# GpSimd's weight sums with a semaphore for each of two loads, its queue used in the heads, and a new order of work in a head

## The chip, the cores and the metric

The kernel runs on one core of one Trainium2 chip. The metric is device time in microseconds (us) of one execution. TensorE does the matrix products, ScalarE (ACT) and VectorE (DVE) the elementwise work, GpSimd (POOL) a little arithmetic, and DMA transfers are issued by SyncE (SP), ScalarE and GpSimd, each in the order of its own program.

## What is computed

One layer of a hybrid encoder over two sequences, of 512 and 256 tokens ("prompt" and "sample"; 768 in all), all in float32:

```
h = rmsnorm(x, pre_norm_g);  proj = h @ w_in                      # 2048 -> 13376 columns
q, k, v, z_attn, z_ssm, xbc, dt = split(proj)                     # 16 heads of 128
attention: softmax over three dilated windows (one additive bias table per head), times silu(z_attn), rmsnorm
ssd:       conv(5)+silu on xbc, Mamba-2 scan in both directions in chunks of 128 tokens, times silu(z_ssm), rmsnorm
mix = concat(attn, ssd) @ w_out;  y = x + rmsnorm(mix)
```

## The kernel before

**Precision.** Every product of the big matrices is made of three matmuls on rounded parts: an operand is rounded to a "hi" part by ScalarE, VectorE subtracts to get the "lo" part, and TensorE adds hi*hi, hi*lo and lo*hi. So a chunk of weights goes DMA, ScalarE (`w_hi`), VectorE (`w_lo`), TensorE.

**Stages.** (1) 0 to 257 us: norms, transposes, first projections. (2) 257 to 1284 us: 34 pairs of column blocks of the input projection, by a scheme of seven products per pair with sums of weights and of activations (TensorE line L1111, VectorE L2399, L2403, L2408). (3) 1284 to 1996 us: the 16 heads. (4) from 1996 us: the output projection with the same seven products (L1273) and the last norms.

**GpSimd in stage 2.** The output projection needs sums of four blocks of `w_out`. GpSimd forms them ahead, in 48 turns of 256 columns, into the DRAM tensor `t_scr`. A turn has four parts: the first two buffers a, b (`first`, two sets that alternate: `stage` and `sq_c` in the rows), the third part d (`w_raw` in the rows) and the fourth part e (`loc_ssum` in the rows); d and e exist once. It does a+=b, stores a, b+=d, d+=a, stores b and d, e+=d, stores e (adds at L502, stores at L508, loads at L485). The loads of d and e count on one semaphore, and their stores on one. After the last turn GpSimd carries the rows of the convolution for heads 1 to 15 (L545 to L551): it loads a head's row, VectorE convolves it between the chunks of a pair (L2481, first in pair 19), ScalarE applies silu (L1705), GpSimd stores it.

**A head.** Each head consumes six chunks of streamed weights (for q, k and the last gates), in twelve half chunks of 12 matmuls (`stream_halves`, L975), that fill TensorE between the steps of the head: scores (L995, L1003), turning (transposing) the probabilities of the prompt (L1013) and of the sample (L1023), attention times v (L1032, L1038), turning x (L1051) and v (L1062), the scan across chunks (L1079) and within chunks (L1090). The sample's turns write PSUM bank 4, which the first of the prompt's four turned banks also used, so they wait until VectorE has made the first `pT_lo` (L2293; semaphore `pt_lo_done`). Attention waits for all four `pT_lo`.

**Order of the engines around it.** Every engine runs its own hand-written list `head(a)`. In ScalarE's, `exp_of_scores` does the six exponentials (L1555, L1559), `load_behind_scores` issues loads and a store, `stream_hi` rounds weights, `q_rounded` rounds q. For an odd head number q comes by DMA through `raw_qk` (L1569, L1579), for an even one from PSUM (L1357). ScalarE's queue also carries the decays (L1496, 1536 KB), the factors `er` (L1500), the matrices `cb` (L1504, one load for four heads), the gates, v, x, the bias strip and the stores of both results of a head to `u_scr` (L1537, L1541). VectorE may write the next head's scores into `probs` only after `oT`, which lies there, is stored (`ua_stored`).

Of the kernel before, what the change touches and what calls it, by code (L numbers as in the profile page):

```python
# [24 lines left out]
P = 128  # L25
# [156 lines left out]
def encoder(nc, x_prompt, x_sample, pre_g, w_in, rel_table, attn_g, conv_w, conv_b, dtb_f, dtb_b,  # L182
# [7 lines left out]
    with ctx:  # L190
# [255 lines left out]
        xc_in, XC_IN = sum_d_in, 32 * SUM_TURNS  # L446
        xc_silu, XC_SILU = bc_silu, 2 * SSM_GROUPS
        xc_out, XC_OUT = sum_d_out, 32 * SUM_TURNS
# [28 lines left out]
        def _(pool):  # L477
# [35 lines left out]
            load_second(0)  # L513
            load_first(1)
            for n in range(SUM_TURNS):
# [4 lines left out]
                pool.wait_ge(sum_d_in, 32 * n + 32)  # L520
# [13 lines left out]
            pool.wait_ge(sum_d_out, 32 * SUM_TURNS)  # L534
# [6 lines left out]
            for h in range(1, HEADS):  # L541
# [9 lines left out]
                pool.dma_start(rows[:, SEQ:T], tap_b[:, P + 6:P + 6 + DEC_SEQ]).then_inc(xc_out, 16)  # L551

# [238 lines left out]
        def _(pe):  # L791
# [274 lines left out]
            def across_chunks(a):  # L1066
                pe.wait_ge(o_out, 2 * a + 2)
                pe.wait_ge(xsc_done, a + 1)
                pe.wait_ge(cb_in, 16 * (a // 4) + 16)
# [100 lines left out]
            def head(a):  # L1170
# [153 lines left out]
        def _(act):  # L1324
# [170 lines left out]
            def load_decays(a):  # L1495
# [3 lines left out]
                for h in range(2):  # L1499
                    act.dma_start(er[64 * h:64 * h + 64, :].rearrange("p (d n) -> p d n", d=2)[:, :, P:T],  # L1500
                                  er_scr.rearrange("(d h) t -> d (h t)", d=2)[:, (2 * a + h) * T + P:(2 * a + h + 1) * T]
                                  .partition_broadcast(64)).then_inc(er_in, 16)
                if a % 4 == 0:
                    act.dma_start(cb, cb_scr[a // 4 * P:(a // 4 + 1) * P, :]).then_inc(cb_in, 16)  # L1504
# [30 lines left out]
            def store_att(a):  # L1535
                act.wait_ge(att_gated, a + 1)
                act.dma_start(u_scr[a * P:(a + 1) * P, :], oT).then_inc(ua_stored, 16)  # L1537

            def store_y(a):
                act.wait_ge(y_gated, a + 1)  # L1540
                act.dma_start(u_scr[(a + HEADS) * P:(a + HEADS + 1) * P, :], x_of(a)).then_inc(ys_stored, 16)  # L1541

            def load_head(a):

                act.wait_ge(diag_ready, 2 * a)
                act.wait_ge(off_read, 2 * a)
                store_att(a - 1)
                load_decays(a)
                if a < LAST:
                    load_zx(za, ZX_ZA, a, za_in)  # L1550

            def exp_of_scores(a):
                act.wait_ge(negmax, 2 * a + 1)
                for t in range(PCH):
                    nc.scalar.activation(probs[:, t * SEQ:(t + 1) * SEQ], probs[:, t * SEQ:(t + 1) * SEQ], ACT.Exp,  # L1555
                                         bias=nmx[:, t:t + 1], accum_out=lsum[:, t:t + 1]).then_inc(probs_exp, 1)
                act.wait_ge(negmax, 2 * a + 2)
# [6 lines left out]
            def load_behind_scores(a):  # L1564
                if a < LAST:
                    load_strip(a + 1)
                    if a % 2 == 0:
                        act.wait_ge(sscores_ready, a + 1)
                        act.dma_start(raw_qk[:, T:2 * T], zx_scr[(ZX_Q + a + 1) * P:(ZX_Q + a + 2) * P, :]  # L1569
                                      ).then_inc(q0_in, 16)  # L1570
                if a > 0:
                    store_y(a - 1)
                    if a < LAST:
# [17 lines left out]
            def probs_rounded(a):  # L1591
                for b in range(PCH):
                    act.wait_ge(pt_ready, 4 * a + b + 1)
                    nc.scalar.activation(pT_hi[:, b * SEQ:(b + 1) * SEQ], ps[:, 4 + b, :], ACT.Copy
                                         ).then_inc(pt_out, 1)
                act.wait_ge(pts_ready, a + 1)
# [162 lines left out]
            act.dma_start(raw_qk[:, T:2 * T], zx_scr[ZX_Q * P:(ZX_Q + 1) * P, :]).then_inc(q0_in, 16)  # L1759
# [1091 lines left out]
```

## Time and profile before

| what | value |
| --- | --- |
| time, median of 3 | 2496.55 us (2493.51 to 2496.97) |
| the profiled execution | 2497.7 us, span 2495.9 us |
| TensorE busy | 2407.0 us, 96% |
| VectorE / ScalarE / GpSimd busy | 1788.7 / 994.3 / 433.3 us |
| granted TensorE clock, mean | 0.986 |

The profile gives the busy time of each engine, the waits of each with the instruction that ended them, timelines, and the time from the issue of a DMA to its landing. A busy TensorE with few waits means that the end is set by TensorE's own work plus those waits.

### The profile page before, as it was taken

The page shows a single profiled execution, that of the slowest core. Times are in us where ns is not written, and L with a number is a line of the kernel's source. Part 1 is how long each engine was busy: PE and PEld are TensorE (multiplying, and loading weights), DVE is VectorE, ACT ScalarE, POOL GpSimd, SP SyncE. Part 2 cuts the span into 40 slices and gives each one's busy share as a digit, 9 for nine tenths or more (in the row PEclk, how much of TensorE's full clock was granted, in tenths as well). Part 3 has the DMA queues.
Part 4 walks back from the last instruction along what each step waited for, and adds up shares of the span by engine and source line. Part 5 has one row for each costly group of instructions (what it writes and reads, how often), then busy time and mean ns, then how long its engine had stood idle before and what let it go on. Part 6 is the DMA issues. An engine that isn't in the chain of part 4 may idle for free. (4 is left out here: it accounts for less than half of the span.)

```text
span 2495.9 us, 36371 instructions
## 1 busy us (share of the span) xinstructions
PE 2407.0 (96%) x13604; PEld 2285.6 (92%) x13604; DVE 1788.7 (72%) x2563; ACT 994.3 (40%) x1664; POOL 433.3 (17%) x673
## 2 busy tenths in 40 slices
PE   7999999999999599999998998999999999999998
PEld 7999999999999599999998998989989978888887
DVE  5676766666666477777757887878778868778867
ACT  5333333333333133333334545454554533333332
POOL 0000366666666411111100000000000000000000
PEclk9999999999999799999999999999999999999999
DMA  5235466565666443344465464554556434454544
GB/s 168 68 113 178 128 199 185 185 184 178 194 192 190 127 124 118 118 120 133 126 223 168 156 210 152 186 184 156 184 174 197 141 137 158 141 174 125 175 156 167
DMA packets 323017, 398.81 MB, mean 160 GB/s; under 512 B 22822, under 2 KB 238310, under 8 KB 319959
## 3 DMA queue, kind: packets, MB, share of 16 engines
q1 hardware_dynamic: 266103, 225.20, 29.7%
q10 hardware_dynamic: 34048, 109.96, 12.7%
q0 software_dynamic: 22752, 62.19, 7.9%
q8 instruction: 65, 1.06, 0.2%
q14 instruction: 49, 0.40, 0.1%
HBM read 309.02 MB, written 95.59 MB: 162 GB/s over the span
## 5 line engine op out<-in xcount | busy, mean ns | idle before, releaser
L1111 PE MATMUL ps<-h_lo,w_hi 128*128 128x384 f32 x1088 | 366.0, 336 | 0.0
L1111 PE MATMUL ps<-h_hi,w_hi 128*128 128x384 f32 x1088 | 365.5, 336 | 0.0
L1111 PE MATMUL ps<-h_hi,w_lo 128*128 128x384 f32 x1088 | 364.8, 335 | 0.0
L2399 DVE TENSOR_TENSOR w_lo<-raw_qk,w_hi 128x512 fp32r<-128x512 f32 x272 | 205.9, 758 | 153.7 <-ACT w_hi L1657 152.6
L1111 PE MATMUL ps<-t_hi,w_hi 128*128 128x384 f32 x816 | 276.6, 339 | 26.4 <-DVE w_lo L2399 26.4
L1111 PE MATMUL ps<-t_hi,w_lo 128*128 128x384 f32 x816 | 276.8, 339 | 0.0
L1111 PE MATMUL ps<-t_lo,w_hi 128*128 128x384 f32 x816 | 275.0, 337 | 0.0
L1657 ACT ACTIVATE w_hi<-raw_qk 128x512 fp32r<-128x512 f32 x272 | 171.2, 630 | 245.1 <-PE ps L1111 245.1
L975 PE MATMUL ps<-h_hi,w_hi 128*128 128x384 f32 x768 | 205.4, 348 | 1.2 <-DVE w_lo L1998 1.2
L1111 PEld LDWEIGHTS ps<-h_lo,w_hi 128*128 128x128 f32 x1088 | 205.1, 189 | 0.0
L1111 PEld LDWEIGHTS ps<-h_hi,w_hi 128*128 128x128 f32 x1088 | 204.5, 188 | 0.0
L1111 PEld LDWEIGHTS ps<-h_hi,w_lo 128*128 128x128 f32 x1088 | 204.4, 188 | 0.0
L975 PE MATMUL ps<-h_hi,w_lo 128*128 128x384 f32 x768 | 198.7, 340 | 0.0
L975 PE MATMUL ps<-h_lo,w_hi 128*128 128x384 f32 x768 | 198.6, 340 | 0.0
L1111 PEld LDWEIGHTS ps<-t_hi,w_hi 128*128 128x128 f32 x816 | 153.7, 188 | 26.7 <-DVE w_lo L2399 26.7
L2399 DVE TENSOR_TENSOR w_lo<-stage,w_hi 128x512 fp32r<-128x512 f32 x136 | 101.6, 749 | 74.5 <-ACT w_hi L1657 74.3
L1111 PEld LDWEIGHTS ps<-t_hi,w_lo 128*128 128x128 f32 x816 | 153.9, 189 | 0.0
L1111 PEld LDWEIGHTS ps<-t_lo,w_hi 128*128 128x128 f32 x816 | 153.1, 188 | 0.0
L2706 DVE TENSOR_TENSOR stage<-stage,ps 128x512 f32<-128x512 f32 x144 | 97.1, 685 | 71.7 <-PE ps L1273 70.8
L1657 ACT ACTIVATE w_hi<-stage 128x512 fp32r<-128x512 f32 x136 | 85.6, 630 | 151.5 <-PE ps L1111 112.3
L1273 PE MATMUL ps<-h_hi 128*128 128x512 f32 x372 | 145.2, 390 | 0.0
L1273 PE MATMUL ps<-h_lo,h_hi 128*128 128x512 f32 x372 | 144.8, 389 | 0.0
(365 smaller groups left out, 5324.1 us busy)
## 6 DMA issues: line engine op xcount, KB each, us to landing
raw_qk<-in_w_in SPq DMA_DIRECT2D x102, 512.0 KB, 4.3
w_raw<-in_w_in SPq DMA_DIRECT2D x144, 256.0 KB, 3.9
stage<-loc_scr ACTq DMA_DIRECT2D x16, 1536.0 KB, 9.6
stage<-t_scr SPq DMA_DIRECT2D x48, 512.0 KB, 3.8
stage<-zx_scr ACTq DMA_DIRECT2D x61, 384.0 KB, 6.1
stage<-in_w_out SPq DMA_DIRECT2D x36, 512.0 KB, 3.7
stage<-in_w_in SPq DMA_DIRECT2D x34, 512.0 KB, 4.2
zx_scr<-w_raw SPq DMA_DIRECT2D x34, 384.0 KB, 3.3
```

The source lines that it names most:

```text
L975: last = nc.tensor.matmul(ps[:, 2 * parity + b, 0:HALF_T], w, h[:, k * T + b * HALF_T:k * T + (b + 1) * HALF_T], start=(c == 0 and kk == 0 ...
L1111: ins = nc.tensor.matmul(ps[:, bank, 0:HALF_T], w, h(k), start=(start and kk == 0 and q == 0), stop=(last and kk == KC - 1 and q == 2), sk ...
L1273: last = nc.tensor.matmul(ps[:, bank, :], m, w, skip_group_check=True, start=(k == 0 and q == 0 and (p == 0 or not chained)), stop=(k == G ...
L1657: nc.scalar.activation(w_hi[:, n_slot(n, pp), :], src, ACT.Copy).then_inc(w_hi_done, 1)
L2399: nc.vector.tensor_tensor(w_lo[:, n_slot(n, pp), :], src, w_hi[:, n_slot(n, pp), :].bitcast(f32), ALU.subtract).then_inc(w_lo_done, 1)
L2706: ins = nc.vector.tensor_tensor(acc[:, o:o + NBW], acc[:, o:o + NBW], ps[:, bank, :], ALU.subtract if turned else ALU.add)
```

## The change

The line numbers of the changed kernel are higher by 3 to 55. Line L485 before is L488 after, L1023 is L1078, L1594 is L1631.

1. **Sums.** `load_second` becomes `load_third` and `load_fourth`, with a semaphore each for load and store. The third part's load waits only for the third part's store. The fourth part is loaded after a turn's first store, and waited for only ahead of the last add.
2. **GpSimd's queue in the heads.** Both stores to `u_scr`, and the loads of `er`, `cb` and of q by DMA, go from ScalarE's list to a list on GpSimd, each with the wait for its buffer.
3. **The sample's turns** stand one half chunk later in TensorE's list.
4. **New order** in the lists of ScalarE and VectorE for a head.

```
-            def load_second(n):
+            def load_third(n):
                 step, k, c = turns[n]
                 if n:
-                    pool.wait_ge(sum_d_out, 32 * n)
+                    pool.wait_ge(sum_d_out, 16 * n)
                 load(second[0], BLOCK_GROUPS[step][1], k, HALF_N + c, sum_d_in)
-                load(second[1], BLOCK_GROUPS[step][1], k, c, sum_d_in)
+            def load_fourth(n):
+                step, k, c = turns[n]
+                if n:
+                    pool.wait_ge(sum_e_out, 16 * n)
+                load(second[1], BLOCK_GROUPS[step][1], k, c, sum_e_in)
...
                 add(a, b)
                 store(a, n, 0, sum_a_out[n % 2])
-                pool.wait_ge(sum_d_in, 32 * n + 32)
+                load_fourth(n)
+                pool.wait_ge(sum_d_in, 16 * n + 16)
                 add(b, d)
                 add(d, a)
                 store(b, n, 1, sum_a_out[n % 2])
                 store(d, n, 2, sum_d_out)
+                pool.wait_ge(sum_e_in, 16 * n + 16)
                 add(e, d)
-                store(e, n, 3, sum_d_out)
+                store(e, n, 3, sum_e_out)
                 if n + 2 < SUM_TURNS:
                     load_first(n + 2)
                 if n + 1 < SUM_TURNS:
-                    load_second(n + 1)
+                    load_third(n + 1)
...
+            def store_att(a):
+                pool.wait_ge(att_gated, a + 1)
+                pool.dma_start(u_scr[a * P:(a + 1) * P, :], oT).then_inc(ua_stored, 16)
+
+            def store_y(a):
+                pool.wait_ge(y_gated, a + 1)
+                pool.dma_start(u_scr[(a + HEADS) * P:(a + HEADS + 1) * P, :], x_of(a)).then_inc(ys_stored, 16)
+
+            def load_er(a):
+                if a > 0:
+                    pool.wait_ge(off_read, 2 * a)
...
+            def load_cb(g):
+                if g > 0:
+                    pool.wait_ge(wmat_done, 4 * g)
...
+            def load_q(i):
+                if i > 0:
+                    pool.wait_ge(sscores_ready, i)
...
+            pool.wait_ge(pads, 3)
+            load_q(0)
+            load_er(0)
+            load_cb(0)
+            for a in range(HEADS):
+                if a > 0:
+                    store_att(a - 1)
+                    load_er(a)
+                    store_y(a - 1)
+                if a % 4 == 0 and a > 0:
+                    pool.wait_ge(sscores_ready, a + 1)
+                    load_cb(a // 4)
+                if a % 2 == 0:
+                    load_q(a + 1)
+            store_att(LAST)
+            store_y(LAST)
...
                 turn_probs(a)
+                stream_halves(a, 7, 1)
                 turn_probs_of_sample(a)
-                stream_halves(a, 7, 1)
                 attend(a)
... (ScalarE)
                 exp_of_scores(a)
-                load_behind_scores(a)
                 stream_hi(m)
-                q_rounded(i)
                 stream_hi(m + 1)
                 stream_hi(m + 2)
+                if i % 2 == 0:
+                    q_rounded(i)
+                exp_of_sample(a)
+                load_behind_scores(a)
                 probs_rounded(a)
+                sample_rounded(a)
...
+                attended_sample(a)
+                x_turned(a)
+                stream_hi(m + 3)
                 attended(a)
+                v_rounded(i)
+                squared(a)
                 if i % 2:
                     k_rounded(i)
-                x_turned(a)
-                attended_sample(a)
-                squared(a)
-                stream_hi(m + 3)
-                v_rounded(i)
                 stream_hi(m + 4)
                 silu_of_gates(a)
+                if i % 2:
+                    q_rounded(i)
... (VectorE)
                 probs_lo(a)
+                if i % 2 == 0 and a < LAST:
+                    q_lo_of(i)
                 stream_lo(m)
+                sample_lo(a)
                 stream_lo(m + 1)
+                stream_lo(m + 2)
                 weighted_decays(a)
                 scaled_x(a)
-                weights_in_chunks()
...
                 v_lo_of(i)
+                square_added(a)
+                weights_in_chunks()
+                stream_lo(m + 3)
...
+                across_read(a)
                 stream_lo(m + 4)
                 attention_gated(a)
-                across_read(a)
-                square_added(a)
```

One turn of GpSimd's sums, as the program lists it (each row is an instruction or a run of equal ones). Before:

```order
L485 DMA sq_c<-in_w_out 128x256 x2
L485 DMA w_raw<-in_w_out 128x256
L485 DMA loc_ssum<-in_w_out 128x256
L502 TENSOR_TENSOR stage<-stage 128x256
L508 DMA t_scr<-stage 128x256
L502 TENSOR_TENSOR stage<-stage,w_raw 128x256
L502 TENSOR_TENSOR w_raw<-w_raw,stage 128x256
L508 DMA t_scr<-stage 128x256
L508 DMA t_scr<-w_raw 128x256
L502 TENSOR_TENSOR loc_ssum<-loc_ssum,w_raw 128x256
L508 DMA t_scr<-loc_ssum 128x256
```

And now:

```order
L488 DMA sq_c<-in_w_out 128x256 x2
L488 DMA w_raw<-in_w_out 128x256
L510 TENSOR_TENSOR stage<-stage 128x256
L516 DMA t_scr<-stage 128x256
L488 DMA loc_ssum<-in_w_out 128x256
L510 TENSOR_TENSOR stage<-stage,w_raw 128x256
L510 TENSOR_TENSOR w_raw<-w_raw,stage 128x256
L516 DMA t_scr<-stage 128x256
L516 DMA t_scr<-w_raw 128x256
```

The load of the fourth part has moved behind the first add and store, and the rest of the turn stands as it stood.

TensorE around the sample's turns in a head (L1023 before). Before:

```order
L1013 MATMUL ps<-sq_c,stage 128x128 x16
L1023 MATMUL ps<-sq_c,stage 128x128 x4
L975 MATMUL ps<-h_hi,w_hi 128x384 x2
L975 MATMUL ps<-h_lo,w_hi 128x384 x2
L975 MATMUL ps<-h_hi,w_lo 128x384 x2
```

And now (L1030 is the stream, L1078 the sample's turns, L1087 attention):

```order
L1030 MATMUL ps<-h_hi,w_hi 128x384 x2
L1030 MATMUL ps<-h_lo,w_hi 128x384 x2
L1030 MATMUL ps<-h_hi,w_lo 128x384 x2
L1078 MATMUL ps<-sq_c,stage 128x128 x4
L1087 MATMUL ps<-pT_hi,v_hi 128x512
```

The 12 stream matmuls of a half chunk now stand ahead of the sample's turns, and attention follows the turns at once.

ScalarE in a head whose next head has its q by DMA, from the exponentials to the rounding of the turned probabilities (`pT_hi`). Before (head 4; the loads of the decays, `er` and `cb` stand just ahead of it):

```order
L1555 ACTIVATE stage,cur<-stage,cur 128x512 x4
L1559 ACTIVATE stage,cur<-stage,cur 128x256 x2
L1508 DMA stage<-strip_scr 128x896
L1569 DMA raw_qk<-zx_scr 128x768
L1541 DMA u_scr<-stage 128x768
L1511 DMA stage<-zx_scr 128x768
L1344 ACTIVATE w_hi<-w_raw 128x512
L1579 ACTIVATE q_hi<-raw_qk 128x768
L1344 ACTIVATE w_hi<-w_raw 128x512 x2
L1594 ACTIVATE pT_hi<-ps 128x512 x4
L1597 ACTIVATE pTs_hi<-ps 128x512
```

And now, a head of the same kind:

```order
L1551 DMA stage<-loc_scr 128x2x1536
L1560 DMA stage<-zx_scr 128x768
L1595 ACT_TABLE_LOAD
L1595 ACTIVATE stage,cur<-stage,cur 128x512 x4
L1399 ACTIVATE w_hi<-w_raw 128x512 x3
L1601 ACTIVATE stage,cur<-stage,cur 128x256 x2
L1557 DMA stage<-strip_scr 128x896
L1560 DMA stage<-zx_scr 128x768
L1631 ACTIVATE pT_hi<-ps 128x512 x4
```

The rounding of q, with its wait for a DMA, has left the place ahead of `pT_hi`, and so have the loads of `er`, `cb` and q and the two stores.

## Rows read from the trace of the kernel before

**Rows 1.** The page's first part: busy us (share of the span) xinstructions.
```profile
PE 2407.0 (96%) x13604; PEld 2285.6 (92%) x13604; DVE 1788.7 (72%) x2563; ACT 994.3 (40%) x1664; POOL 433.3 (17%) x673
```

**Rows 2.** Waits of TensorE: us in total, times, longest us.
```profile
PE ps L1023 <- DVE pT_lo L2293: 36.7, 16, 7.1
...
PE ps L1111 <- DVE w_lo L2399: 26.4, 1, 26.4
...
PE ps L1306 <- DVE h_lo L2594: 2.0, 1, 2.0
...
PE ps L975 <- DVE w_lo L1998: 1.2, 1, 1.2
```

**Rows 3.** Timeline of VectorE, then TensorE, near 850: start us, us, what, [idle before <-releaser].
```profile
818.86 0.68 DVE L2399 TENSOR_TENSOR w_lo<-stage,w_hi 128x512 fp32r<-128x512 f32 x1
...
850.27 0.68 DVE L2481 TENSOR_SCALAR ps<-sq_c,conv_cols,vec_cols 128x384 f32<-128x384 f32 x1 [30.73 <-DMA stage<-zx_scr]
...
852.18 0.69 PE L1111 MATMUL ps<-t_hi,w_hi 128*128 128x384 f32 x1 [26.37 <-DVE w_lo L2399]
```

**Rows 4.** Stretches of 20 us: PE, PEld, DVE, ACT, POOL busy, PEclk, DMA share, GB/s.
```profile
780.00:800.00 20.00, 20.00 (x117) 20.00 (x116) 14.62 (x15) 7.63 (x14) 15.97 (x21) 1.00 0.47 147
...
840.00:860.00 20.00, 7.82 (x32) 7.82 (x33) 9.73 (x17) 1.64 (x3) 5.45 (x12) 0.57 0.17 50
```

**Rows 5.** Waits of GpSimd from 289 to 846 us: in total, times, longest.
```profile
POOL sq_c L502 <- DMA loc_ssum<-in_w_out: 36.6, 23, 3.1
...
POOL w_raw L485 <- DMA t_scr<-loc_ssum: 34.0, 34, 2.7
...
POOL stage L502 <- DMA loc_ssum<-in_w_out: 33.3, 24, 2.8
```

**Rows 6.** Timeline of GpSimd, one turn of the sums.
```profile
555.42 0.56 POOL L508 DMA_DIRECT2D t_scr<-loc_ssum  x1 [0.45 <-POOL loc_ssum L502]
...
557.76 0.54 POOL L485 DMA_DIRECT2D w_raw<-in_w_out  x1 [0.71 <-DMA t_scr<-loc_ssum]
...
558.36 0.54 POOL L485 DMA_DIRECT2D loc_ssum<-in_w_out  x1
...
559.96 0.56 POOL L508 DMA_DIRECT2D t_scr<-sq_c  x1 [0.31 <-POOL sq_c L502]
...
561.03 0.73 POOL L502 TENSOR_TENSOR sq_c<-sq_c,w_raw 128x256 f32<-128x256 f32 x1 [0.51 <-DMA loc_ssum<-in_w_out]
```

**Rows 7.** GpSimd's loads (L485) from 300 to 840 us: us from issue to landing.
```profile
DMA to landing us min/median/max: 2.5/3.1/5.3
```

**Rows 8.** Timeline of TensorE: sample's turns of heads 0, 6, 7 and 15.
```profile
1330.52 1.08 PE L1023 MATMUL ps<-sq_c,stage 128*128 128x128 f32 x4 [7.14 <-DVE pT_lo L2293]
...
1590.30 0.63 PE L1023 MATMUL ps<-sq_c,stage 128*128 128x128 f32 x4 [1.38 <-DVE pT_lo L2293]
...
1631.65 0.63 PE L1023 MATMUL ps<-sq_c,stage 128*128 128x128 f32 x4 [0.87 <-DVE pT_lo L2293]
...
1979.75 0.63 PE L1023 MATMUL ps<-sq_c,stage 128*128 128x128 f32 x4 [0.87 <-DVE pT_lo L2293]
```

**Rows 9.** Timelines of head 4: ScalarE's rounding of q, VectorE's pT_lo.
```profile
1500.61 0.84 ACT L1579 ACTIVATE q_hi<-raw_qk 128x768 fp32r<-128x768 f32 x1 [8.19 <-DMA raw_qk<-zx_scr]
...
1503.08 2.48 DVE L2293 TENSOR_TENSOR pT_lo<-ps,pT_hi 128x512 fp32r<-128x512 f32 x4 [4.81 <-ACT pT_hi L1594]
```

**Rows 10.** Timeline of VectorE, head 7: decays, sample normalised, pT_lo.
```profile
1622.80 3.36 DVE L2089 TENSOR_TENSOR stage<-stage,loc_ssum 128x3072 f32<-128x3072 f32 x1 [1.00 <-DMA stage<-loc_scr]
...
1629.73 0.62 DVE L2284 TENSOR_SCALAR stage<-stage,cur 128x256 f32<-128x256 f32 x2
...
1630.81 2.48 DVE L2293 TENSOR_TENSOR pT_lo<-ps,pT_hi 128x512 fp32r<-128x512 f32 x4 [0.46 <-PE ps L1013]
```

**Rows 11.** Loads of the decays (L1496), 1560 to 1640 us: issue to landing.
```profile
DMA to landing us min/median/max: 9.5/9.7/10.0
```

**Rows 12.** DMA issues by line: engine, count, KB each, median us to landing.
```profile
u_scr<-stage ACTq DMA_DIRECT2D x32, 384.0 KB, 4.9
```

More of the change, by code:

```diff
@@ L444, in encoder @@
         r_stored, R_STORED = hot_in, 48
-        xc_in, XC_IN = sum_d_in, 32 * SUM_TURNS
+        xc_in, XC_IN = sum_d_in, 16 * SUM_TURNS
         xc_silu, XC_SILU = bc_silu, 2 * SSM_GROUPS
-        xc_out, XC_OUT = sum_d_out, 32 * SUM_TURNS
+        xc_out, XC_OUT = sum_d_out, 16 * SUM_TURNS
+        sum_e_in, ER_IN = er_in, 16 * SUM_TURNS
+        sum_e_out, CB_IN = cb_in, 16 * SUM_TURNS
         XS_IN = 32
@@ L512, in _ @@
             load_first(0)
-            load_second(0)
+            load_third(0)
             load_first(1)
@@ L551, in _ @@
                 pool.dma_start(rows[:, SEQ:T], tap_b[:, P + 6:P + 6 + DEC_SEQ]).then_inc(xc_out, 16)
+            def store_att(a):
[7 more added lines that the diff above has]
+                    pool.wait_ge(off_read, 2 * a)
+                for h in range(2):
+                    pool.dma_start(er[64 * h:64 * h + 64, :].rearrange("p (d n) -> p d n", d=2)[:, :, P:T],
+                                   er_scr.rearrange("(d h) t -> d (h t)", d=2)[:, (2 * a + h) * T + P:(2 * a + h + 1) * T]
+                                   .partition_broadcast(64)).then_inc(er_in, 16)
+            def load_cb(g):
+                if g > 0:
+                    pool.wait_ge(wmat_done, 4 * g)
+                pool.dma_start(cb, cb_scr[g * P:(g + 1) * P, :]).then_inc(cb_in, 16)
+            def load_q(i):
+                if i > 0:
+                    pool.wait_ge(sscores_ready, i)
+                pool.dma_start(raw_qk[:, T:2 * T], zx_scr[(ZX_Q + i) * P:(ZX_Q + i + 1) * P, :]).then_inc(q0_in, 16)
+            pool.wait_ge(pads, 3)
[14 more added lines that the diff above has]
+            store_y(LAST)
         @block.sync
@@ L1068, in across_chunks @@
                 pe.wait_ge(xsc_done, a + 1)
-                pe.wait_ge(cb_in, 16 * (a // 4) + 16)
+                pe.wait_ge(cb_in, CB_IN + 16 * (a // 4) + 16)
                 if a < LAST:
@@ L1498, in load_decays @@
                               .partition_broadcast(P)).then_inc(decay_in, 16)
[L1499 to L1504, printed above, removed]
             def load_strip(i):
@@ L1533, in square_first @@
                 nc.scalar.activation(usq_first[(k + 1) % 2], u_first[k], ACT.Square).then_inc(usq_done, 1)
[L1535 to L1541, printed above, removed]
             def load_head(a):
                 act.wait_ge(diag_ready, 2 * a)
-                act.wait_ge(off_read, 2 * a)
-                store_att(a - 1)
                 load_decays(a)
                 if a < LAST:
+                    act.wait_ge(att_gated, a)
                     load_zx(za, ZX_ZA, a, za_in)
@@ L1566, in load_behind_scores @@
                     load_strip(a + 1)
[L1567 to L1573, printed above, removed]
+                    if a > 0:
+                        act.wait_ge(y_gated, a)
                         load_zx(zs, ZX_ZS, a, zs_in)
@@ L1595, in probs_rounded, with sample_rounded @@
                                          ).then_inc(pt_out, 1)
+            def sample_rounded(a):
                 act.wait_ge(pts_ready, a + 1)
@@ L1829, in _ @@
             exp_of_scores(LAST)
-            load_behind_scores(LAST)
             stream_hi(STREAM_CHUNKS - 2)
             stream_hi(STREAM_CHUNKS - 1)
+            exp_of_sample(LAST)
             probs_rounded(LAST)
+            sample_rounded(LAST)
             exp_of_decays(LAST)
@@ L2294, in probs_lo, with sample_lo @@
                                             ).then_inc(pt_lo_done, 1)
+            def sample_lo(a):
                 dve.wait_ge(pts_out, a + 1)
```

20 lines of the change are left out of this document (8 added, 12 removed).

## Prediction

> **What bounds the kernel now.** I read the page's first part first: TensorE is busy for 2407.0 us [rows 1]. What is left is small, so the next view is TensorE's waits: 36.7 us in 16 waits ahead of the sample's turns (L1023) for `pT_lo`, one wait of 26.4 us in the pairs (L1111), 2.0 us at the first part of the output projection (L1306) and 1.2 us at the entry to the heads [rows 2]. The reader should see that two places hold nearly all of it, and that the change touches both. It removes no matmul, so it can bring back only waits, and the clock that is lost behind them.
>
> **The long wait.** VectorE stands for 30.73 us at its first convolution step (L2481), until a load by GpSimd lands; everything behind it, the `w_lo` of the pair too, is late, and TensorE waits 26.37 of these [rows 3]. GpSimd issues that load only after its 48 turns of sums. So the turns must end 26.4 us earlier to free TensorE and 30.7 us earlier to free VectorE. The clock adds to this: at full clock 117 matmuls take 20 us (0.171 us each), in the stretch with the end of the stall 32 take 7.82 at a mean granted clock of 0.57 [rows 4]; 7.82 - 32 x 0.171 = 2.3 us. The place is worth 28.7 us.
>
> **What the sums gain.** Three waits in GpSimd's turns matter [rows 5]: 34.0 us ahead of the load of the third part, for the store of the fourth, and 36.6 + 33.3 = 69.9 us ahead of b+=d, for the load of the fourth. (1) The third part now waits for its own store, which is issued an add and two queue slots earlier; in the turn shown the fourth's store, issued at 555.42, released the load at 557.76 [rows 6], 2.34 us later, and the third's store had gone out 0.56 + 0.74 + 0.45 + 0.56 us before that (issue, add, wait for the add, issue). I take the 34.0 us as gone. (2) Ahead of b+=d the wait is now for the third part's load alone. From its issue to the end of the store that follows, with the fourth's issue in between, pass some 2.8 us (557.76 to 560.52, [rows 6]); the loads land in 2.5 to 5.3 us, 3.1 in the middle [rows 7]. So 0.3 to 0.7 us per turn stay of 69.9 / 48 = 1.46: a gain of 36 to 55 us. (3) The fourth part's load is awaited after that wait, two adds and two issues, over 4 us from its issue: nearly free. Its issue of 0.54 us is moved, not added. Sum: 70 to 89 us less GpSimd time, 34 if (2) brings nothing. Even the lowest is over 30.7, so the wait goes whole: **-28.7 us**, and the rest buys nothing.
>
> **The waits in the heads.** The least of the 16 is 0.87 us: one `pT_lo` after the end of the prompt's turns [rows 8]. The stream's half chunk that now stands there takes 12 x 0.171 = 2.05 us and covers it. But next comes attention, which needs all four `pT_lo`: 2.48 us from the start of the first [rows 10], against 2.05 + 0.4 for half chunk and turns. So the small wait isn't gone but shrinks to 0.1 to 0.2 us.
> What is over 0.87 is 36.7 - 16 x 0.87 = 22.8 us. In head 4, one of four heads that load `cb`, ScalarE stands 8.19 us in `q_rounded` for the load of q, behind the decays, `er` and `cb` in one queue, and VectorE then 4.81 us for `pT_hi` [rows 9]. The change takes q's rounding away from there (it is needed only at the next scores) and the load of `cb` out of the burst. I take all of this excess as gone, except what VectorE's own chain leaves.
> The clock again: from head 0 to head 15 pass 1979.75 - 1330.52 = 649.2 us; a head without excess takes 1631.65 - 1590.30 - 0.87 = 40.48; 15 of these are 607.2, the waits within are 36.7 - 7.1 = 29.6, and 12.4 us are left [rows 8]. Turns after a long wait run slower (1.08 us for the four against 0.63), and waits of about 1 us cost nothing of this kind. I put the 12.4 to the clock; with the long waits it goes. Heads: 36.7 + 12.4 = 49.1 us to be had.
>
> **What stays or comes.** VectorE's chain from the decays' load to `pT_lo` is nearly as long as TensorE's path. In head 7 the decays land 1.00 us after VectorE could use them, the last step ahead of `pT_lo` ends at 1630.35, and `pT_lo` starts at 1630.81 after 0.46 us of waiting for TensorE [rows 10]. So a margin of 0.46 us: a landing that is later by more costs TensorE the rest, in every head. The load takes 9.5 to 10.0 us [rows 11]. It is issued a store earlier (0.4 us), without strip, q and `cb` behind; but `er` (640 KB) now comes from another queue beside it, instead of behind it, though it starts before the decays do. I take a landing about as now, and with the 0.1 to 0.2 from above 0.5 us of wait per head: **+8 us** (3 to 25).
> `ua_stored` gates the next scores; the store took 4.9 us from ScalarE's queue [rows 12] and is now issued when the gate multiply ends, no later than before: nothing. q and `cb` are asked for at the scores and used over 10 us later: nothing. VectorE's moved sums and squares stand where it waited before: nothing; if that cover fails it shows in the same wait, within the range above.
> In the last head the decays' exponential now waits for the sample's rounding, which is a half chunk later, and the chain to L1306 goes through it: **+2 us** (0 to 4). At the entry GpSimd's loads of q, `er` and `cb` (2.7 MB) start beside the first convolution's load, whose lateness TensorE now pays with 1.2 us [rows 2]: **+1.5 us** (-1.2 to 4).
>
> **Sum.** 28.7 + 49.1 - 8 - 2 - 1.5 = 66.3 us less. The profiled execution had 2497.7 us, 1.8 over its span and 1.15 over the median. 2497.7 - 66.3 = 2431.4; on the median 2430.
>
> A rule of the skill speaks against the change. The Trainium skill ("DMA: Bandwidth & Descriptors", section "SWDGE vs HWDGE vs iDMA") says that a DMA engine takes turns between GpSimd's ring and those of the other issuers. By it `er` and the stores take share from the decays, which today go ahead of `er`; no row here has GpSimd's queue beside the decays. The same skill ("SBUF — State Buffer", "SBUF: two separate sides") says that GpSimd can't write descriptors while VectorE runs a two-port operation. By this the moved transfers would start late; the sum goes by the rows.
>
> **Rivals.**
> *Decays late (A).* The landing comes 1.5 to 2.5 us later, through `er` and a store beside it. Then 15 x (1.5 - 0.46) = 16 or 15 x (2.5 - 0.46) = 31 us come on top: 2446 to 2461. For it: the margin is thin [rows 10]. Against: nearly the same bytes are in flight already, and 0.4 us are won at the issue.
> *Decays very late (B), slower.* If all 1.4 MB of `er` and the two stores went ahead of the decays at their rate (1536 KB in 9.7 us [rows 11], 158 KB/us), they would land 8.9 us later. The gain is used up from 0.46 + 66 / 15 = 4.9 us on. At 6 us: 15 x 5.54 = 83, time 2513. Against: `er` starts first and half of these bytes move before the decays do.
> *The sums don't shorten (C).* If the adds or the queue itself set the turn, the stall stays: 2430 + 28.7 = 2459. Against: 104 us of waits are named, and a third is enough.
> *All clean (D).* No new wait, no cost at either end: 2430 - 11.5 = 2418 or a little less.
>
> **Chances.** Forecast 0.64 (2420 to 2442), A 0.22, B 0.04, C 0.06, D 0.04. A measurement of this kernel tells about 0.2% from no change. Faster 0.94, same 0.02, slower 0.04. The range 2414 to 2464 holds forecast, D, A's span and C.
>
> **What would show it.** Right: no wait at L2481 and none in the pairs; GpSimd's sums end before 815; `pT_hi` in ScalarE waits only for TensorE; TensorE's wait moves from the sample's turns to the first attention matmul, under 0.6 us each; heads 40.5 to 41 us long; granted clock 1.0 in them. Wrong: VectorE waits over 2 us for the decays (A, B), or still at L2481 (C); GpSimd's stores land later than 6 us.

## The result and the profile after

| | before | changed |
| --- | --- | --- |
| time, median of 8 | 2493.75 us (2491.95 to 2496.97) | 2473.97 us (2470.47 to 2484.68) |
| the profiled execution | 2497.7 us, span 2495.9 | 2472.1 us, span 2470.3 |
| granted TensorE clock, mean | 0.986 | 0.993 |
| first of the sample's turns of head 0 to the last of head 15 | 1330.5 to 1980.1: 649.6 us | 1299.3 to 1955.0: 655.7 us |

The ratio is 0.9926, 95% interval 0.9910 to 0.9941: 20 us faster, where 66 were forecast, and above the range (2414 to 2464). The last row of the table says where to look: up to the heads the change gains 31 us, and in the heads, where 41 more were to come, it loses 6.

The changed kernel's page, first part, against [rows 1]:

```profile
PE 2409.2 (98%) x13604; PEld 2280.5 (92%) x13604; DVE 1786.7 (72%) x2563; ACT 995.1 (40%) x1664; POOL 466.1 (19%) x750
```

TensorE's waits from 1230 to 2010 us (us in total, times, longest), against [rows 2]:

```profile
PE ps L1068 <- DVE stage L2318: 17.5, 8, 4.2
PE ps L1058 <- DVE cur L2294: 10.0, 7, 1.9
PE ps L1117 <- DMA stage<-zx_scr: 5.7, 6, 3.6
PE ps L1361 <- DVE h_lo L2640: 3.9, 1, 3.9
PE ps L1087 <- DVE pT_lo L2335: 2.2, 5, 1.1
```

The 26.4 us in the pairs are gone, and so are the 36.7 us at the sample's turns. In their place TensorE waits at the prompt's turns (L1068) for VectorE's normalised probabilities, and at the sample's scores (L1058), where it did not wait before.

GpSimd's waits from 289 to 846 us, against [rows 5]:

```profile
POOL zx_scr L560 <- ACT stage L1744: 60.7, 1, 60.7
POOL stage L510 <- DMA w_raw<-in_w_out: 20.8, 20, 2.5
...
POOL sq_c L510 <- DMA w_raw<-in_w_out: 17.8, 18, 2.8
POOL loc_ssum L510 <- DMA loc_ssum<-in_w_out: 15.1, 16, 1.9
POOL stage L488 <- DMA t_scr<-stage: 7.8, 9, 2.0
```

The wait ahead of b+=d is down from 69.9 to 38.6 us, of the 34.0 us ahead of the load of the third part 2.3 are left, and 15.1 us are new, for the fourth. The stores of `w_raw` in the turns ran from 295.5 to 841.9 us before and run from 293.6 to 765.1 now: the sums end 77 us earlier (from first to last they take 75 us less), and GpSimd stands 60.7 us at its next step.

VectorE's waits for DMAs from 1230 to 2010 us, in the changed kernel:

```profile
DVE stage L2131 <- DMA stage<-loc_scr: 36.7, 12, 6.2
DVE stage L2294 <- DMA u_scr<-stage: 19.7, 7, 3.3
DVE stage L2083 <- DMA stage<-zx_scr: 8.3, 1, 8.3
```

The kernel before had here, for the decays (`stage<-loc_scr`):

```profile
DVE stage L2089 <- DMA stage<-loc_scr: 18.8, 14, 2.7
```

That wait has doubled. The second line is all but new: the next scores wait for the store of the attention's result. These transfers in the list of DMA issues (queue, count, KB each, median us from issue to landing):

```profile
stage<-loc_scr ACTq DMA_DIRECT2D x16, 1536.0 KB, 11.9
u_scr<-stage POOLq DMA_DIRECT2D x32, 384.0 KB, 8.0
stage<-er_scr POOLq DMA_DIRECT2D x32, 320.0 KB, 10.5
```

Against 9.6 us for the decays and 4.9 for the stores [rows 12]. The loads of the decays in heads 2 to 15 (fastest, median, slowest), against [rows 11]:

```profile
DMA to landing us min/median/max: 11.1/11.9/15.1
```

Head 8 shows how it comes about. GpSimd's and ScalarE's issues, VectorE, then TensorE's prompt's turns (start us, us, what, [idle before <-releaser]):

```profile
1625.04 0.56 POOL L566 DMA_DIRECT2D u_scr<-stage  x1 [36.17 <-DVE stage L2372]
1625.59 1.20 POOL L576 DMA_DIRECT2D stage<-er_scr  x2
```
```profile
1625.94 0.38 ACTq L1551 DMA_DIRECT2D stage<-loc_scr  x1
```
```profile
1640.12 3.36 DVE L2131 TENSOR_TENSOR stage<-stage,loc_ssum 128x3072 f32<-128x3072 f32 x1 [5.29 <-DMA stage<-loc_scr]
1643.40 0.17 DVE L2315 RECIPROCAL cur<-cur 128x4 f32<-128x4 f32 x1
1643.61 1.67 DVE L2318 TENSOR_SCALAR stage<-stage,cur 128x512 f32<-128x512 f32 x4
```

The two loads of `er` go out 0.35 us ahead of the decays and on another queue. The decays land 14.2 us after their issue, VectorE stands 5.29 us, and since the normalising (L2318) is listed behind the step that needs the decays, TensorE waits 3.28 us for it at 1645.34. The DMA engines have no slack there: in the stretches from the issue of the decays to their landing, after and before (PE, PEld, DVE, ACT, POOL busy, PEclk, DMA share, GB/s), they are full either way.

```profile
1625.90:1640.20 14.30, 14.30 (x81) 13.79 (x82) 7.46 (x21) 5.39 (x12) 2.56 (x5) 1.00 1.02 321
```
```profile
1571.60:1581.40 9.80, 9.80 (x56) 9.29 (x55) 6.29 (x19) 3.58 (x8) 0.00 (x0) 1.00 0.98 322
```

So the question was not how many bytes but which go first.

The median hides that the heads differ. In heads 2, 4, 8, 12 and 15 the first load of `er` goes out 0.28 to 0.35 us ahead of the decays, and these land in 13.0 to 15.1 us. In heads 6, 10 and 14 it is 0.2 us ahead and they land in 11.1 to 11.7; in the odd heads up to 13 it goes out 0.6 to 0.9 us behind, and they land in 11.1 to 12.5. The first five heads hold 16.1 of the 17.5 us at L1068. In all eight heads with such a wait it is the landing less 10.9 us (14.2 - 10.9 = 3.3 in head 8).

One head later the store's lateness shows, on VectorE and then TensorE:

```profile
1679.55 0.69 DVE L2294 CUSTOM_DVE_ANT_0 stage<-ps,stage 128x512 f32<-128x512 f32 x1 [3.31 <-DMA u_scr<-stage]
```
```profile
1680.31 0.39 PE L1058 MATMUL ps<-k_hi,q_hi 128*128 128x256 f32 x1 [1.92 <-DVE cur L2294]
```

The store was issued at 1671.37, behind a gate multiply that now stands after the read across chunks, and on another queue the decays had gone out at 1671.32:

```profile
1671.32 0.38 ACTq L1551 DMA_DIRECT2D stage<-loc_scr  x1
```

It took 8.1 us to land. The attention's stores of heads 0 to 14 (L566; fastest, median, slowest) in the changed kernel, and then those of all 16 heads (L1537) in the kernel before:

```profile
DMA to landing us min/median/max: 3.6/5.3/8.1
```
```profile
DMA to landing us min/median/max: 2.3/4.5/5.1
```

Looked at one by one, those issued at 1539.94, 1625.04 and 1715.34 land in 3.8 to 4.1 us, and those at 1583.10, 1671.37 and 1758.16 in 7.4 to 8.1: every other head (6.8 to 8.1 over all of them). In the slow ones the decays go out 0.04 to 0.34 us ahead of the store, in the fast ones 0.74 to 0.90 us behind it. Before, the store stood ahead of the decays in one queue.

### The profile page after: what moved, and what is told of

It reads as the page before. It is cut to its first block and busy times, and to the rows that moved or that the text cites. A ratio compares the mean times of both kernels' runs of the same rounds, so it can differ in the third digit from the quotient of the medians.

```text
span 2470.3 us, 36360 instructions
## 1 busy us (share of the span) xinstructions
PE 2409.2 (98%) x13604; PEld 2280.5 (92%) x13604; DVE 1786.7 (72%) x2563; ACT 995.1 (40%) x1664; POOL 466.1 (19%) x750
## 3 DMA queue, kind: packets, MB, share of 16 engines
q0 software_dynamic: 29168, 95.62, 12.2%
## 5 line engine op out<-in xcount | busy, mean ns | idle before, releaser
L2443 DVE TENSOR_TENSOR w_lo<-raw_qk,w_hi 128x512 fp32r<-128x512 f32 x272 | 214.3, 789 | 154.6 <-ACT w_hi L1696 153.2
L1030 PE MATMUL ps<-h_hi,w_hi 128*128 128x384 f32 x768 | 205.2, 348 | 0.0
L1030 PE MATMUL ps<-h_lo,w_hi 128*128 128x384 f32 x768 | 197.5, 338 | 0.0
L1030 PE MATMUL ps<-h_hi,w_lo 128*128 128x384 f32 x768 | 197.0, 337 | 0.0
L1399 ACT ACTIVATE w_hi<-w_raw 128x512 fp32r<-128x512 f32 x140 | 85.6, 626 | 150.5 <-PE ps L911 88.4
## 6 DMA issues: line engine op xcount, KB each, us to landing
stage<-loc_scr ACTq DMA_DIRECT2D x16, 1536.0 KB, 11.9
```

The costliest lines, as they stand in the source:

```text
L1030: last = nc.tensor.matmul(ps[:, 2 * parity + b, 0:HALF_T], w, h[:, k * T + b * HALF_T:k * T + (b + 1) * HALF_T], start=(c == 0 and kk == 0 ...
L1399: nc.scalar.activation(w_hi[:, c, :], w_raw[:, c, :], ACT.Copy).then_inc(w_hi_done, 1)
L2443: nc.vector.tensor_tensor(w_lo[:, n_slot(n, pp), :], src, w_hi[:, n_slot(n, pp), :].bitcast(f32), ALU.subtract).then_inc(w_lo_done, 1)
```

## The experiments

The theory that is called S in what follows: `er`, on GpSimd's queue, shares the DMA engines with the decays instead of following them. Rivals: the new order of VectorE and ScalarE is itself worse; the store's place is what costs; the number of issues or descriptors counts, not the bytes. Each median is of 4 runs, and "less" is its distance to the median of 7 runs of the kernel before on the same chip. That was 2495.04 us for the sums alone, the queues back, `er` back and the early gate alone; 2492.52 for part 3, `er` late, and the two versions that add the gate to a moved `er`; 2496.13 for the two with fewer bytes of `er` and for the entry. The 95% intervals of the ratios reach some 4 us to either side. The changed kernel had 19.8 less.

**Parts alone.** First the sums alone (part 1 of the change, nothing else):

> The kernel before with part 1 alone: the third and fourth part of the sums on semaphores of their own; nothing in the heads is changed. All theories: the 26.4 us wait of TensorE in the pairs and the clock behind it go, 28.7 us by the prediction, so 2493.75 - 28.7 = 2465, some 9 us under the changed kernel (2474). If so, the changes in the heads together cost about 9 us. If it lands near 2474 instead, the heads cost nothing and part 1 brings only 20.

2465.04 us (2462.53 to 2467.77), 30.0 less, ratio 0.9875 (0.9859 to 0.9892). TensorE's wait at the sample's turns is as before:

```profile
PE ps L1034 <- DVE pT_lo L2304: 38.4, 16, 7.9
```

So the sums are worth 30.0 us, and parts 2 to 4 together make the kernel 9 to 10 us slower, though the wait that they were to remove is gone. Next the sums and part 3:

```
                 turn_probs(a)
+                stream_halves(a, 7, 1)
                 turn_probs_of_sample(a)
-                stream_halves(a, 7, 1)
```

> The kernel before with the sums (2465.0) and the sample's turns half a chunk later, nothing else: old queues, old order. The prediction's step for this part: each of 16 waits shrinks from 0.87 us to 0.1 to 0.2, what is over 0.87 stays; 16 x 0.7 = 11 us less, 2454. Rival: attention now waits for the four pT_lo by as much as the turns waited before, nothing gained, 2463 to 2467.

2456.81 us (2454.55 to 2459.22), 35.7 less, ratio 0.9853 (0.9837 to 0.9870): part 3 is worth 5.7 us by the distances, about half of the 11 that were expected, and the intervals of the two runs just overlap. What stays at the sample's turns is in four heads, those that load `cb`, and the small wait has moved to attention (L1043):

```profile
PE ps L1034 <- DVE pT_lo L2304: 15.8, 4, 5.5
...
PE ps L1043 <- DVE pT_lo L2304: 6.1, 9, 1.1
...
PE ps L1317 <- DVE h_lo L2605: 3.5, 1, 3.5
```

L1317, the first of the output projection, was 2.0 us with the sums alone: the later turns cost the tail 1.5. Next everything but part 2; stores, `er`, `cb` and q stay on ScalarE's queue (cut):

```
+                act.wait_ge(off_read, 2 * a)
+                store_att(a - 1)
                 load_decays(a)    # now with er behind the decays, and cb for every fourth head
...
-                    load_er(a)    # GpSimd
```

> The changed kernel with part 2 undone altogether: both stores and the loads of er, cb and q stand in ScalarE's queue in the old order (store, decays, er, cb; q and the second store behind the exponentials), while sums, sample's turns and the new order of work stay. Theory S: the heads come to what the prediction had for them, decays in 9.5 to 10 us, waits of TensorE in the heads 8 to 12 us in all; 2430 to 2440. Theory O: 2465 to 2476, with the waits where they are now. Theory G: 2445 to 2460, since the store is issued as late as in the changed kernel but lands in 4.5 us.

2447.13 us (2444.57 to 2448.08), 47.9 less, ratio 0.9803 (0.9787 to 0.9820). It was expected at 2430 to 2440 and is 7 us above that, but 28 us below the version with the queues changed: the new order is good (12 us over part 3 alone), and the loss is in part 2. Its decays took 10.8 us in the middle, its stores 4.2. VectorE still waited 31.2 us for the decays, nearly as long as the 36.7 of the changed kernel, but no landing after head 0 took over 12.2 us and TensorE waited only 6.8 us at the prompt's turns. This points to the few very late landings as what costs. Why they take 10.8 us there and 9.6 in the kernel before, in the same queue order, is left open.

**The place of `er`.** Only `er` back behind the decays on ScalarE's queue; stores, `cb` and q stay with GpSimd:

```
                               .partition_broadcast(P)).then_inc(decay_in, 16)
+                for h in range(2):
+                    act.dma_start(er[...], er_scr[...]).then_inc(er_in, 16)
...
+                act.wait_ge(off_read, 2 * a)
                 load_decays(a)
...
-                    load_er(a)    # GpSimd
```

> The changed kernel with one thing undone: the er factors (640 KB a head) are loaded by ScalarE's queue again, right behind the decays, instead of by GpSimd's queue beside them. Theory S (sharing: what stands in another queue takes DMA time from the decays and the store of the attention result): the decays land in about 10 us again instead of 11.9 in the median, TensorE's waits at the prompt's turns (17.5 us) shrink to under 6, the store lands sooner and the waits at the sample's scores (10.0 us) fall; time 2445 to 2455. Theory O (the new order of ScalarE's and VectorE's work makes the chain longer, whatever the queues): nothing moves by over 5 us, 2470 to 2476. Theory G (the gate multiply stands later in VectorE's list, so the store starts too late): the waits at the sample's scores stay at 10, the others may fall; 2460 to 2470.

2442.70 us (2441.16 to 2444.48), 52.3 less, ratio 0.9787 (0.9771 to 0.9803). Thirty-two us come from two issues per head; the decays land in 9.1 us, the wait at the prompt's turns is gone, that at the sample's scores stays:

```profile
stage<-loc_scr ACTq DMA_DIRECT2D x16, 1536.0 KB, 9.1
u_scr<-stage POOLq DMA_DIRECT2D x32, 384.0 KB, 7.4
```
```profile
PE ps L1056 <- DVE cur L2297: 8.9, 7, 1.7
```

This leaves open whether the other queue is at fault, or the moment. So `er` on GpSimd's queue, but later, behind VectorE's first normalising of the head:

```
                     store_att(a - 1)
-                    load_er(a)
                     store_y(a - 1)
...
+                if a > 0:
+                    pool.wait_ge(normed, 6 * a + 1)
+                    load_er(a)
```

> The changed kernel with er still on GpSimd's queue, but loaded later: after VectorE has normalised the first scores, when the decays have landed. It tells the two forms of theory S apart. S1 (what hurts is that er moves at the same time as the decays): decays land in 9 to 10 us, TensorE's waits at the prompt's turns go, 2438 to 2446 as with er behind the decays (2442.7). S2 (GpSimd's queue is slow or held up by VectorE whatever the time): er lands as late as its issue plus over 12 us and the stores stay slow; TensorE or VectorE waits for er at the read of the scan, time over 2455.

2443.73 us (2440.89 to 2446.32), 48.8 less, ratio 0.9796 (0.9780 to 0.9813). The queue is not at fault: the same bytes on the same queue, 13 to 18 us behind the decays, cost next to nothing.

```profile
stage<-loc_scr ACTq DMA_DIRECT2D x16, 1536.0 KB, 8.9
u_scr<-stage POOLq DMA_DIRECT2D x32, 384.0 KB, 6.3
stage<-er_scr POOLq DMA_DIRECT2D x32, 320.0 KB, 6.8
```

The DMA share in its stretch of the decays is 0.96, nearly as before, and they land 3 us sooner than in the changed kernel.

**Bytes or issues.** `er` early as in the changed kernel, but half and then nearly none of its columns for heads 1 to 15, with as many issues (what is left out keeps head 0's values, so the results are not those of the layer):

```
+                end = T if a == 0 else P + 320      # and P + 8
-                    pool.dma_start(er[...][:, :, P:T], ...)
+                    pool.dma_start(er[...][:, :, P:end], ...)
```

> The changed kernel, but for heads 1 to 15 the two loads of er bring 320 of the 640 columns of each part (320 KB in place of 640 KB), at the same place of GpSimd's queue, as many descriptors, each half as long; the columns left out keep head 0's values, so the sample's result is not the reference's. Theory S (the bytes of er share the DMA engines with the decays): the decays' landing falls half way from 11.9 us (changed kernel) to 8.9 (er later), to 10.2 to 10.6, and the time half way from 2474 to 2444: 2455 to 2463. Rival N (not the bytes but the number of descriptors, or the two issues on the queue): landing 11.5 to 12 us, time 2468 to 2475.

2459.40 us (2455.21 to 2466.55), 36.7 less: half way between 19.8 and 48.8 is 34.3. The time is the one of theory S, the landing is not: 11.9 us in the middle, which is what the rival said, with 29.5 us of VectorE's wait in 9 heads. The profiled execution was the slowest of the four (2466.55), and the table below compares like heads.

> The changed kernel, but for heads 1 to 15 the two loads of er bring 8 of the 640 columns of each part (8 KB in place of 640 KB), at the same place of GpSimd's queue; the columns left out keep head 0's values, so the sample's result is not the reference's. Theory S (bytes): decays land in 8.5 to 9.2 us, and the time is that of er loaded later, 2440 to 2446, with the wait at the sample's scores (DVE cur) still about 9 us in seven heads, since that one comes from the store of the attention's result. Rival N (descriptors or issues): landing over 11 us, time over 2462. Rival P (what er cost is more than the decays: the store too): time under 2438 and no wait at the sample's scores.

2446.76 us (2441.92 to 2448.18), 49.4 less, as much as with `er` late. All the issues are there and cost nothing that the time shows, so it is what they move. The landing of the decays, median of like heads in us:

| | heads 2, 4, 8, 12 | odd heads 1 to 13 |
| --- | --- | --- |
| changed kernel, 640 KB of `er` | 14.2 | 11.8 |
| 320 KB | 12.7 | 11.0 |
| 8 KB | 11.1 | 9.5 |
| `er` late, 640 KB | 8.9 | 8.9 |

So in like heads half of the bytes does bring the landing down, by a little less than half of what `er` late brings. With 8 KB the decays still took 9.9 us over all heads, where 8.5 to 9.2 were expected, and left VectorE 11.1 us of wait in 6 heads (TensorE 2.0). The three longest landings (10.6, 12.1 and 11.7 us) are those of heads 4, 8 and 12, in which GpSimd issues `cb` (1664 KB) 8.1 us behind the decays. That is a hint only, since with `er` behind the decays the same heads landed in 8.3 to 9.3 us.

One thing these two runs don't part: bytes and packets. GpSimd's queue (packets, MB, share) in the changed kernel, then with half and with 8 KB:

```profile
q0 software_dynamic: 29168, 95.62, 12.2%
```
```profile
q0 software_dynamic: 28208, 90.70, 11.9%
```
```profile
q0 software_dynamic: 27728, 85.91, 11.3%
```

Over 15 heads that is 64 packets less per head, and then 96. Half of the bytes were also half of the packets of `er` (64 of 128), and with 8 KB there were 32. The number of descriptors was thus not kept as the expectations had it; only the number of issues was. The waits with 8 KB:

```profile
PE ps L1059 <- DVE cur L2295: 8.2, 7, 1.7
...
PE ps L1069 <- DVE stage L2319: 2.0, 2, 1.2
```

**The store.** The attention's gate ahead of the read across chunks, on VectorE, the rest as changed:

```
+                attention_gated(a)
                 across_read(a)
                 stream_lo(m + 4)
-                attention_gated(a)
```

> The changed kernel with one step of VectorE moved: the gate multiply of the attention result stands ahead of the read of the scan across chunks, where VectorE now stands idle for 1.4 us, so the store on GpSimd's queue is issued some 3 us earlier. Theory G: the waits at the sample's scores (10.0 us) go, and the store and er are out of the way of the decays; 2455 to 2465. Theory S alone: the store lands earlier but er still waits for the read and runs beside the decays; waits at the scores fall by half, the decays still land late; 2465 to 2472. Theory O: within 3 us of 2474.

2470.70 us (2469.73 to 2474.28), 24.3 less, 4.5 more than the changed kernel, which is about the width of the noise. The wait at the sample's scores is gone, and the one at the prompt's turns grows, since `er` is issued behind that store and now starts 0.8 to 2.4 us ahead of the decays (12.8 us to landing):

```profile
PE ps L1068 <- DVE stage L2318: 25.4, 14, 3.4
```

With `er` late the same edit has its full worth:

> The same, and the gate multiply of the attention result ahead of the read of the scan across chunks. With er out of the burst the first store is what is left beside the decays (8.9 us of waits at the sample's scores with er behind the decays, from VectorE's wait for that store). Theory S with G as its second term: those waits go, 2430 to 2438. If the earlier store brings nothing: as the run without it, within 3 us.

2434.78 us (2433.72 to 2436.15), 57.7 less, ratio 0.9764 (0.9747 to 0.9780): 8.9 us under `er` late alone, which is the 9.0 us of wait at the sample's scores. With `er` behind the decays on ScalarE's queue it was worth nothing that the noise would show:

> The changed kernel with er behind the decays on ScalarE's queue and the gate multiply early. 2442.7 less the 8.9 us of waits at the sample's scores: 2433 to 2438. It goes with the run before to say which queue er should have once the time is right; both theories of the queue give the same here.

2442.06 us (2436.92 to 2445.47), 50.5 less, where 2433 to 2438 was expected. The wait at the sample's scores goes, but four others of 1.5 to 3.2 us stand beside it, and the decays land in 9.7 us. The spread of its runs is wide, and the reason is left open.

**The entry.** Last, on top of the version with both edits, `er` and `cb` of head 0 are loaded at the same place as in the other heads:

```
-            load_er(0)
-            load_cb(0)
             for a in range(HEADS):
...
-                if a % 4 == 0 and a > 0:
+                if a % 4 == 0:
...
-                if a > 0:
-                    pool.wait_ge(normed, 6 * a + 1)
-                    load_er(a)
+                pool.wait_ge(normed, 6 * a + 1)
+                load_er(a)
```

> The version with er later and the attention's gate earlier (2434.8 us), and er and cb of head 0 also behind the first scores and the first normalise in GpSimd's queue, as in every other head, in place of ahead of the heads. Theory E (the 4.0 us of TensorE's wait for the load of the first v tile at 1277, and the first part of VectorE's wait there, come from 1.2 MB of er and cb in flight beside it): that wait falls to under 1 us and the time to 2430 to 2432. Rival F (the load is late because ScalarE issues it late, after its waits for SyncE's stores): the wait stays at 3.5 to 4.6 us and the time at 2434 to 2436. Slower than 2437 would mean that head 0 now waits for cb or er.

2432.63 us (2431.34 to 2435.23), 63.5 less, ratio 0.9753 (0.9736 to 0.9769), the lowest median of all, though within the noise of the version without this edit. The 4.0 us at the first v are gone, and 2.0 of `w_lo` stand there instead. Its waits from 1230 to 2010 us, all of them:

```profile
PE ps L1360 <- DVE h_lo L2639: 3.6, 1, 3.6
PE ps L1144 <- DVE stage L2377: 3.0, 7, 0.7
PE ps L1116 <- DMA stage<-zx_scr: 2.5, 4, 1.1
PE ps L1029 <- DVE w_lo L2039: 2.0, 1, 2.0
```

From the sample's turns of head 0 to those of head 15 it takes 1914.1 - 1297.6 = 616.5 us, where the forecast had 607.2 + 8 = 615.

## Why the prediction was wrong

**Right: the sums.** Forecast -28.7, measured -30.0 alone. The sums took 75 us less (they end 77 earlier) against 70 to 89. The waits that stay are a little larger than I had them (38.6 us ahead of b+=d, 0.8 per turn against 0.3 to 0.7), and "nearly free" for the fourth part was 15.1 us, but the margin over 30.7 us took all that.

**Right: what was to be had in the heads.** 49.1 us of waits and clock were there: the version with `er` late, the gate early and the entry mended brings 616.5 us for a stretch that took 649.6, less than 2 us from the forecast. The wait at the sample's turns went whole, and attention's stayed small (2.2 us in 5 waits).

**The step that failed: "I take a landing about as now"**, with +8 us for it. I had seen that `er` comes from another queue beside the decays, and argued that nearly the same bytes are in flight. They are, but before they stood behind the decays in one queue, so the decays went first. Now the landing was 11.9 us in the middle instead of 9.6, and 13.0 to 15.1 in five heads. The waits that hang on it, at the prompt's turns and at attention, are 17.5 + 2.2 = 19.7 us instead of 8. The runs with `er` elsewhere put all its costs together at 29 us (48.8 - 19.8). The margin of 0.46 was read from the old order and was wrong too, on the safe side: in the new one TensorE waits from a landing of 10.9 us on, 1.3 above the old median. And the lateness does not cost the same in every head: five heads pay 16.1 us, and in the odd heads VectorE waits for the store first. Two of the signs that the prediction named for "wrong" came: VectorE waited over 2 us for the decays in eight heads, and GpSimd's stores landed in 8.0 us.

The Trainium skill ("DMA: Bandwidth & Descriptors", section "SWDGE vs HWDGE vs iDMA") has that a DMA engine takes turns between GpSimd's ring and the others. By this rule the decays lose share to whatever stands in GpSimd's queue and to nothing behind them in their own; the 11.9 us beside `er` and the 9.1 with `er` behind agree. The 10.8 us with everything on ScalarE's queue agree less well. The prediction cited it, and gave the trace's silence more weight than it deserved.

**A term that was missing: the store, "nothing".** In every other head it is issued as late as before (1.6 to 1.9 us after the matmuls within chunks begin, against 1.6), in the rest 0.7 to 0.8 us after, as I wrote, but that was half of the matter: where the decays go out just ahead of it on the other queue it lands in 6.8 to 8.1 us, and before it never took over 5.1. `er` is not the cause: with `er` behind the decays or later the slowest store still took 7.7 and 7.6 us, and the wait stayed. VectorE waits 19.7 us in 7 heads at the next scores, and TensorE 10.0. The gate moved ahead gets the store out before the decays; that brought 8.9 us, once `er` was out of the way. That it is the decays which hold the store is argued from this order in time. No run took them away from a late store, and with the gate early the stores that went out 4.1 to 4.2 us ahead of the decays still took 6.6 to 6.9 us, for a reason that no run shows.

**The clock.** I gave back 12.4 us for it, on the condition that the long waits go. They were replaced by others of up to 4.2 us. By the working of the prediction: 655.7 - 607.2 - 31.8 us of waits between these points (17.5 + 10.0 + 2.2 + 2.1 for v) leaves 16.7. The granted clock accounts for 10.2 of it. There are six short stretches at half clock (0.50, which is 1.2 GHz), 20.5 us together, and each begins within 1.2 us of the end of a wait of 1.9 to 4.2 us (heads 2, 4, 8, 9, 12, 15). One of them shows in this row of 10 us, which begins 1.5 us before the end of head 4's wait (1471.53; columns as above):

```profile
1470.00:1480.00 10.00, 8.47 (x43) 7.99 (x44) 8.60 (x16) 4.61 (x6) 0.00 (x0) 0.83 0.22 74
```

In the kernel before such stretches sum up to 28.4 us between the same points, so 14.2 us were lost, where the prediction had 12.4. In the fastest version there are none, and no wait there is over 1.15 us; with `er` late there are none from 1282 to 1946 us, with waits of up to 1.7 us. The other 6.5 us of the 16.7 are not placed. In the fastest version some 4 us are left in the same way (616.5 - 607.2 - 5.5 of waits), so a part of it is that the 40.48 us of a head, read from one head, were too few.

So the 44 us between forecast and result are 11.7 more for the landing, 10.0 for the store, 10.2 for the clock, 2.1 for v and about 1 at the entry, together 35; the other 9 are not placed.

**Tail and entry.** Tail: forecast +2, and L1361 waits 3.9 us against 2.0 [rows 2]; the run with part 3 shows it by itself (3.5 against 2.0). Entry: forecast +1.5; the 1.2 us are gone, but 3.6 us at the first v are new, +2.4.

**The rivals.** What happened is rival A by its mechanism; its landing, 1.5 to 2.5 us later, was right too in the middle (2.3). Its price was too low in all, since it took the clock as restored and the store as free, though the wait itself, which it priced at 15 x (landing - 0.46), came out smaller. A kernel in which a landing decides was worth more than a chance of 0.22.

## What to carry to other kernels

Moving a load to another queue doesn't only free the issuing engine: it takes away the order that a common queue gave. Where the DMA engines are full, as they were here (share 0.98 to 1.02), put what is awaited first ahead, and issue everything that isn't urgent after its landing, on whatever queue; here that was worth 29 us, and a whole new order without it was worth less than nothing. When a margin is a few tenths of a us, bound the landing by letting all bytes that could be beside it share, and price the clock along with the wait.

## What the runs showed of the hardware

**Shares.** 640 KB on GpSimd's queue made 1536 KB on ScalarE's land 2.3 to 3 us later in the middle (11.9 against 9.6 before and 8.9 with `er` late), at nearly the same total rate (321, 322 and 342 GB/s). How much depends on tenths of a us at the issue: 14.2 us where the first half went out 0.35 us ahead (heads 2, 4, 8, 12), 11.8 where it went out 0.6 to 0.9 us behind (no run varied this moment alone). At the decays' rate before (158 KB/us) 640 KB take 4.1 us, an estimate. Against the 9.9 of the same four heads before, the decays gave up all of that; against the 9.5 of the odd heads before, a little over half.

**GpSimd's issues beside VectorE.** With `er` late, one of the two issues of its loads takes 2.0 to 2.5 us in each of the 15 heads and the other 0.6 to 0.7, against 0.61 (at most 0.62) for every one in the changed kernel; the 1337 ns in the row are the middle between the two kinds. Kernel with `er` late, the loads' line, then GpSimd and VectorE in head 8:

```profile
L576 POOL DMA_DIRECT2D stage<-er_scr x30: 608/1337/2532, 1337.5 to 1921.4; - x30
```
```profile
1630.25 2.68 POOL L576 DMA_DIRECT2D stage<-er_scr  x2 [4.14 <-DVE stage L2320]
```
```profile
1629.46 1.67 DVE L2320 TENSOR_SCALAR stage<-stage,cur 128x512 f32<-128x512 f32 x4
1631.05 1.75 DVE L2247 TENSOR_SCALAR stage<-stage 128x3072 f32<-128x3072 f32 x1
```

GpSimd's two issues end at 1632.93, just after VectorE's multiply by one operand (1632.80). In all 15 heads the long issue spans the whole of that multiply (L2247, 1.75 us) and ends behind it. The Trainium skill ("SBUF — State Buffer", "SBUF: two separate sides") says that GpSimd can't write descriptors while VectorE runs a two-port operation; the trace agrees here, though no run took the multiplies away. It cost nothing, since nobody waits for `er` then.
